# Hybrid encoder layer on eight cores: GpSimd splits seven more weight slices of the input projection

### What is the reference?

```python
h = rms_norm(x, ln_g[i])
proj = h @ w_in[i]                       # 1024 x 1024 @ 1024 x 3328
qa, ka, va, ga, qb, kb, vb, gb = jnp.split(proj, list(SPLITS), axis=-1)
qa = rms_norm(qa...) * scale; ka = rms_norm(ka...)
ya = mixture_of_dilations(qa, ka, va, rel_bias)          # 8 heads, dilated windows
qb = apply_rope(rms_norm(qb...), cos, sin) * scale
kb = apply_rope(rms_norm(kb...), cos, sin)
yb = gqa_dense_blocks(qb, kb, vb)                        # 8 heads, 2 key/value heads
y = jnp.concatenate([ya * silu(ga), yb * silu(gb)], axis=-1)
x = x + y @ w_out[i]
x = x + (p[i] @ w_ple[i]) * sigmoid(x @ w_pgate[i])
```

### Which lines change?

GpSimd splits slices 46 and 47 and slices 51 to 55, in order, after its key/value slices; ScalarE and VectorE leave these seven out. The wait ahead of GpSimd's clearing of a part of `VA` counts the additional splits.

```diff
 def by_pool(s):
-    return S_OUT <= s < S_OUT + PAIRS or SLICES[s][0] == "in" and SLICES[s][2] == KVB
+    return S_OUT <= s < S_OUT + PAIRS or SLICES[s][0] == "in" and (
+        SLICES[s][2] == KVB or SLICES[s][1:3] in ((KT - 1, GA), (KT - 1, GB)) or s >= S_VA + 3)
...
             if step < KT - 3:
                 return by_act(STEPS[step + 2])
-            gates_7 = by_act(STEPS[KT - 1])
             if step < KT - 1:
-                return gates_7[:2] if step == KT - 3 else gates_7[2:] + [S_VA]
+                return by_act(STEPS[KT - 1]) if step == KT - 3 else [S_VA]
-            return [S_VA + k for k in {KT - 1: (1,), KT: (2,), KT + 1: (3, 4), KT + 2: (5,), KT + 3: (6, 7)}.get(step, ())]
+            return [S_VA + k for k in {KT - 1: (1,), KT: (2,)}.get(step, ())]
...
-            for s in range(S_GATES, S_VA):
+            for s in range(S_GATES, S_OUT):
...
                 if by_pool(s):
                     split_slice(s)
             gp.wait_ge(xn_sq, MT)
-            gp.wait_ge(w_lo_pool, KT)
+            gp.wait_ge(w_lo_pool, split_count(S_OUT - 1))
             gp.memset(VAT[HD:, LAST_M].bitcast(F32), 0.0).then_inc(va_zero, 1)
```

### What does the profiler show before the change?

How to read it: one execution, slowest core, us unless ns; L and a number is a source line. 1 busy time by engine, 2 the same in 40 slices (tenths; PEclk the granted TensorE clock), 3 DMA queues, 4 the chain that set the end, 5 groups by cost and what they waited for, 6 DMA issues and landing times.

```text
span 194.5 us, 3137 instructions; the slowest of 8 cores (193.3 to 194.5 us)
## 1 busy us (share of the span) xinstructions
PE 187.8 (97%) x1067; PEld 160.7 (83%) x1067; DVE 151.5 (78%) x271; ACT 132.5 (68%) x251; POOL 71.2 (37%) x98
## 2 busy tenths in 40 slices
PE   7999999999999999998999989999999999999992
PEld 3588888888999999976788868889999988878891
DVE  5478979811998899899899985898998974496941
ACT  5267758502978886797699745599888985645920
POOL 4000000042735520100000099999999996320000
PEclk9999999999999999999999999999999999999999
DMA  6899999999999999648211740179889724579011
GB/s 158 254 315 343 318 338 349 243 227 217 327 301 319 299 298 294 151 105 132 66 54 54 170 53 0 56 184 147 175 176 284 132 52 108 190 163 315 35 54 54
DMA packets 22527, 36.54 MB, mean 188 GB/s; under 512 B 2208, under 2 KB 9120, under 8 KB 22512
## 3 DMA queue, kind: packets, MB, share of 16 engines
q1 hardware_dynamic: 21360, 32.16, 62.3%
q10 hardware_dynamic: 1152, 4.19, 6.8%
HBM read 35.78 MB, written 0.57 MB: 187 GB/s over the span
## 4 chain that ended last, share of the span: by engine, by line
PE 48%; POOL 23%; DVE 19%; ACT 4%; issue 4%; POOLq 0%; ACTq 0%
PE ps L1286 12%; PE ps L1284 12%; PE ps L1285 12%; POOL w_low L678 9%; DVE KTA L1086 4%; PE ps L1331 4%; PE ps L1346 4%; DVE w_low L977 3%; POOL w_high L677 3%; POOL OT L685 2%; POOL late_ht L678 2%; ACT w_high L750 1%; ACT KTA L819 1%; POOL w_low L677 1%; POOL late_ht L677 1%
## 5 line engine op out<-in xcount | busy, mean ns | idle before, releaser
L1284 PE MATMUL ps<-w_high,hT 128*128 128x512 f32 (+1 forms) x166 | 58.8, 354 | 0.0
L1286 PE MATMUL ps<-w_low,hT 128*128 128x512 f32 (+1 forms) x166 | 57.9, 349 | 0.0
L1285 PE MATMUL ps<-w_high,hT 128*128 128x512 f32 (+1 forms) x166 | 57.8, 348 | 0.0
L977 DVE TENSOR_TENSOR w_low<-w_loaded,w_high 128x512 fp32r<-128x512 f32 x57 | 36.8, 688 | 9.5 <-ACT w_high L750 9.4
L750 ACT ACTIVATE w_high<-w_loaded 128x512 fp32r<-128x512 f32 x57 | 33.6, 623 | 13.5 <-PE ps L1286 6.0
L1286 PEld LDWEIGHTS ps<-w_low,hT 128*128 128x128 f32 x166 | 31.4, 189 | 4.1
L1284 PEld LDWEIGHTS ps<-w_high,hT 128*128 128x128 f32 x166 | 31.4, 189 | 3.9
L1285 PEld LDWEIGHTS ps<-w_high,hT 128*128 128x128 f32 x166 | 31.4, 189 | 3.8
L677 POOL CAST w_high<-w_loaded 128x512 fp32r<-128x512 f32 (+1 forms) x17 | 8.8, 519 | 52.1 <-PE ps L1286 45.3
L678 POOL TENSOR_TENSOR w_low<-w_loaded,w_high 128x512 fp32r<-128x512 f32 (+1 forms) x17 | 22.4, 1317 | 1.4
L1207 DVE TENSOR_TENSOR PT<-ps,PT 128x512 fp32r<-128x512 f32 (+1 forms) x32 | 18.4, 617 | 4.0 <-ACT PT L917 4.0
(11 more groups left out here) (211 smaller groups left out, 381.3 us busy)
## 6 DMA issues: line engine op xcount, KB each, us to landing
w_loaded<-stream_d SPq DMA_DIRECT2D x48, 256.0 KB, 9.6
x_rows<-x_rows_d ACTq DMA_DIRECT2D x8, 512.0 KB, 8.0
hT_loaded<-stream_d SPq DMA_DIRECT2D x7, 512.0 KB, 11.0
w_loaded<-w_out_d SPq DMA_DIRECT2D x13, 256.0 KB, 3.9
w_loaded<-w_pgate_d SPq DMA_DIRECT2D x13, 256.0 KB, 5.8
U<-strip_scratch SPq DMA_DIRECT2D x8, 216.0 KB, 6.9
w_loaded<-stream_d SPq DMA_DIRECT2D x8, 128.0 KB, 10.6
U<-strip_scratch SPq DMA_DIRECT2D x8, 128.0 KB, 7.0
```

The costliest lines, as they stand in the source:

```text
L977: dv.tensor_tensor(low(s), loaded(s), high(s).bitcast(F32), ALU.subtract).then_inc(w_lo_dve, 1)
L1284: pe.matmul(dst, lhs[0], rhs[0], start=first, stop=False, skip_group_check=skip)
L1285: pe.matmul(dst, lhs[1], rhs[0], start=False, stop=False, skip_group_check=skip)
L1286: return pe.matmul(dst, lhs[0], rhs[1], start=False, stop=last, skip_group_check=skip)
```

### What were the times without the change?

| what | value |
|---|---|
| time, median of 3 | 195.99 us |
| profiled execution, its own time | 196.36 us |
| its span, slowest core (3); all cores | 194.5 us; 193.3 to 194.5 us |
| busy PE / DVE / ACT / POOL | 187.8 / 151.5 / 132.5 / 71.2 us |
| granted TensorE clock, slowest core | 1.00 |
| one 128x512 split on GpSimd, 112.5 to 131 us | copy 0.61 us, subtraction 1.28 us |
| one 128x512 split on ScalarE, VectorE (mean) | copy 0.62 us, subtraction 0.69 us |

### What was predicted before the run?

TensorE, close to full between 75 and 115 us, was taken as the bound; closing its gaps less collisions, 0.85 + 0.55 - 0.4 = 1.0 us, which later stages should keep, gave 195.0 us (194.3 to 196.1).

### What happened to the run time?

The edit cost 0.59% of the run time.

The changed kernel takes 197.31 us (median) against 196.16 us (median) for the kernel before, a difference of 1.15 us; the ratio is 1.0059, 95% interval 1.0044 to 1.0075. Three of the changed kernel's ten executions and four of the ten of the kernel before were slow (over 213 us): the medians take them in, the ratio compares the others, whose means are 197.16 and 196.00 us. The profiled execution of the changed kernel took 197.55 us, with a span of 195.8 us on its slowest core (6).

A forecast was written before the change was run, and what follows sets the result against it.

The forecast's parts named there:

- two gaps of 0.85 and 0.55 us: TensorE idle between 75 and 115 us, before a normed item's transpose and the first scores: at most about 1.4 us returns.
- the chain to the norm: ScalarE's high halves, then the transposed item's halves, then VectorE's norm: two of three copies leave, about 1.1 us earlier.
- the first gap: TensorE's wait before a transpose of a normed item, for VectorE's norm: its 0.85 us should close.
- The gap of 0.55 us before the first scores: Ends with VectorE's dense-key subtractions: five fewer subtractions ahead, some 3 us, should close its 0.55 us.
- GpSimd has room: GpSimd, idle from 82 to 111 us, can take seven splits of 1.9 us, whose users come late enough.
- The collisions: GpSimd and VectorE both reading SBUF, about 83.5 to 95 us: two of 0.3 us, less spare, cost about 0.4 us.
- counter case: GpSimd holds VectorE for most of a 1.28 us subtraction at two or three norms, 86 to 95 us: 196.6 us.

The follow-up runs named there:

- spare work: Kernel before, plus seven GpSimd copies and seven subtractions of 128x512 into a tile nobody reads: 197.9 us against 194.0 us at the full clock, second call.
- gate slices alone: Against the kernel before, only slices 46 and 47 go to GpSimd: 194.4 us against 194.0 us at the full clock.
- value slices alone: Against the kernel before, only slices 51 to 55 go to GpSimd: 195.3 us against 194.0 us at the full clock.

### Why was the prediction wrong?

It forecast 195.0 us (194.3 to 196.1), faster; measured were 197.31 us against 196.16 us, slower by 0.59%.

The main cause: GpSimd's added copies and subtractions and VectorE's instructions with two inputs in SBUF stand still for each other, up to a whole instruction at a time, and VectorE is the engine that TensorE waits for in this stretch. With GpSimd's seven added splits shrunk to 4 columns (their low halves left out, TensorE's work and all waits and signals as changed), cores at the full clock took 191.1 us against 194.0 us before; with seven copies and seven subtractions by GpSimd added to the kernel before, on a tile nobody reads, they took 197.9 us. So the relief of ScalarE and VectorE is worth 2.9 us and the collisions, by the difference to the changed kernel's 194.8 us, 3.7 us. These are mean spans of the cores that kept the full clock (mean 0.98 or more); in the calls with these variants most cores were granted 0.86 of it, and the changed kernel's 194.8 us come from another call. In the changed kernel's own profile the stretch from 74 us to the first scores grew by 1.5 us, and 0.6 us came back behind it.

- *TensorE is close to full, and its two gaps of 0.85 and 0.55 us are what can be won.* Too small. Without the gaps and without GpSimd's reads 2.1 us went between 74 us and the first scores, since the first matmuls behind a gap come later too, and 0.6 us after it.
- *Two of three copies leave ScalarE ahead of the halves of a transposed item, so the chain to the norm comes 1.1 us earlier and the first gap closes.* The queue was read rightly: with GpSimd's reads taken away, VectorE began the low half of that item 9.86 us after the transposes at 74 us, against 11.18 us before. In the changed kernel it was 11.88 us, 0.7 us later than before. The relief was spent earlier in the same queue: two pairs of VectorE's subtractions between 75 and 82 us took 1.1 us longer each, the statistics that ScalarE waits for came 1.5 us late (83.87 us against 82.39), the two copies less gave 1.05 us of that back, and the next subtraction on VectorE was held again, 0.95 us in place of 0.69.
- *The gap of 0.55 us before the first scores closes.* It did: no wait before them.
- *GpSimd has room, and its slices are needed late enough.* Right: TensorE never waited for GpSimd.
- *The collisions give back about 0.4 us: two of 0.3 us at the norms between 86 and 95 us.* This is the step that failed, in its place and in its size. In place: GpSimd's splits of the two gate slices fall at 75 to 81 us, where VectorE makes two pairs of subtractions; each pair went from 1.28 to 2.38 us, and that stretch was left out of the sum. In size: 0.3 us was what one trace row happened to show, the end of a GpSimd subtraction of 128x256. The price is what is left of GpSimd's instruction when VectorE's turn comes, here up to 1.1 us of the 1.28 us of a 128x512 subtraction: single instructions of 0.68 us took 1.79, 1.75, 1.15 and 0.96 us. The last 1.0 us of idle time came from such a subtraction (1.75 us at 93.83 us), which is no norm, and which TensorE waited for. The sum was loose too: two collisions of 0.3 us less the 0.3 to 0.4 us to spare are 0.2 to 0.3 us, and 0.4 us was taken. The prediction's own counter case, GpSimd holding VectorE for most of a subtraction two or three times, at 196.6 us, is near to what happened, with the holds at other instructions; a slower kernel had been given a chance of 0.14.

The Trainium skill, in SBUF — State Buffer, section "SBUF: two separate sides", says that a GpSimd instruction that reads SBUF and a VectorE instruction with two SBUF inputs contend for one pair of ports under an exclusive lock, held for the whole instruction, with the other blocked. By that rule, the trace agrees: in the changed kernel VectorE's second subtraction of the pair at 75.69 us took 1.79 us and ended 0.55 us after GpSimd's, and instructions with an input in PSUM kept their 1.39 us a pair.

At the lower clock, a mean of 0.86, the same changes made no difference (ratios 0.9985 to 1.0012): TensorE had no gap there between 70 and 140 us in any of the four variants profiled (splits shrunk, spare work, gate slices alone, value slices alone), so neither the relief nor the collisions reached the end. The collisions were also fewer, as the instructions met at other times: with GpSimd's work on the unused tile VectorE's two-input instructions in this stretch lost about 1.6 us at the lower clock (80 to 105 us) against 4.3 us at the full clock (75 to 97 us).

### What carries over to other kernels?

An idle GpSimd is not free help for VectorE: before work is handed over, lay its expected times over VectorE's two-input SBUF instructions, all along the chain from the first split on, and charge what is left of GpSimd's instruction, up to nearly all of it (here 1.1 of 1.28 us), for each that overlaps; GpSimd's work beside VectorE's instructions with an input in PSUM, or with one input, cost nothing here. When one row shows a collision, take its mechanism (who held whom until when), not its duration, as the price. The charge is a bound, since the wait can fall on GpSimd instead: in the kernel before, its subtraction of 128x256 begun at 59.91 us took 2.14 us in place of 0.73 us, and VectorE's two subtractions beside it kept their 1.27 us. And see at which TensorE clock a helper's lateness binds: a gain or loss in the gaps can vanish on a chip that grants less.

### What did the runs show of the hardware that was not expected?

Cores of one execution differ in clock: in an execution of the kernel with GpSimd's seven splits shrunk, cores 0 to 3 had a mean of 0.998 and 190.6 to 191.7 us, cores 4 to 7 0.858 and 211.3 to 211.9 us.

TensorE's clock fell after a long gap. In the kernel before with GpSimd's work on an unused tile added, after the idle 3.11 us before 91.65 us, windows of core 0 show (length, busy us of PE, PEld, DVE, ACT and POOL, then the granted clock, DMA share, GB/s):

```profile
91.00:92.00 1.00, 0.35 (x3) 0.35 (x4) 0.97 (x3) 0.15 (x1) 0.94 (x2) 1.00 0.03 12
92.00:93.00 1.00, 1.00 (x6) 0.76 (x5) 1.00 (x5) 0.00 (x0) 0.92 (x2) 0.80 0.00 0
93.00:94.00 1.00, 1.00 (x4) 0.81 (x3) 0.97 (x3) 0.33 (x2) 0.94 (x2) 0.50 0.06 16
...
95.00:96.00 1.00, 1.00 (x4) 0.81 (x3) 0.94 (x4) 0.01 (x1) 0.94 (x2) 0.50 0.00 0
96.00:97.00 1.00, 1.00 (x6) 0.83 (x5) 1.00 (x3) 0.00 (x0) 0.47 (x1) 0.99 0.00 0
```

The clock was at 1.2 GHz (0.50) from 93 to 96 us, already with TensorE busy again, and back at 2.4 GHz by 97 us. Three microseconds at half rate and one at 0.80 lose 1.7 us by estimate (three times 0.50 and once 0.20), against the 1.5 us that are left of this kernel's loss of 3.9 us when its 2.4 us of added idle time are taken off, and the 1.57 us by which this step (91.65 to 97.75 us) was longer than in the kernel before. The gaps of the changed kernel, 1.02 us at most, left its clock at 1.00. No run varied the length of a gap by itself.
